# A diffusion layer: three token blocks normed in place ahead of the modulation weights, units in turn over the blocks

### What is the reference?

```python
def trunk_layer(x, cond, lp, layer_idx, rope, k_ctx, v_ctx):
    ...
    shift1, scale1, gate1, shift2, scale2, gate2 = ada_modulation(cond, w_ada, b_ada)   # silu(cond) @ w_ada + b_ada
    h = rmsnorm(x, n1) * (1 + scale1) + shift1
    proj = h @ w_in                                # 1024 -> 256 + 768 + 768 + 768
    xf, q, k, v = jnp.split(proj, ...)
    q = rmsnorm(q..., qg); k = rmsnorm(k..., kg)   # per head half of 64
    if rope is not None:
        q, k = apply_axial_rope(q, *rope), apply_axial_rope(k, *rope)
    if k_ctx is not None:
        k_all, v_all = concatenate([k, k_ctx]), concatenate([v, v_ctx])
    ...
    o = diff_attention(q, k_all, v_all, lam)       # two softmaxes, subtracted
    o = rmsnorm(o, subg) * (1.0 - lam_init)
    mix = jnp.concatenate([fourier_mix(xf), o], axis=-1) @ w_out
    x = x + gate1 * mix
    h2 = rmsnorm(x, n2) * (1 + scale2) + shift2
    x = x + gate2 * conv_glu(h2, w_gate, w_up, conv_w, conv_b, w_down)
    return x, k, v
```

### Which lines change?

The norm of all three blocks is made in x itself and not in a buffer of its own; x is loaded again, later, for the residual. Blocks 0 and 1 are loaded first on GpSimd's queue, ahead of the modulation weights. All squares, norms and scalings stand ahead of the first unit in the programs of their engines. Every feature group takes the blocks in turn. The five input weights have a slot each, two of them in block 0's place once it has been used. The Fourier part begins at step 8, its fold is spread over four steps, and the value tiles stand in steps 21 to 42, mostly every second one. The cached values are loaded earlier, and the waits ahead of attention stand at the steps that need them.

```diff
-        xn_r = [carve(R0 + 36864 + q * 4096, [128, 2, 512]) for q in range(4)]
...
-        xf32 = carve(R0, [128, 2, 1024])
-        u_tok = carve(R0, [128, 8, 512], BF16)
-        dfts = carve(R0 + 8192, [128, 4, 1024], BF16)
-        bS = carve(R0 + 16384, [128, 512])
-        win_slots = [carve(R0 + 61728 + i * 8192, [128, 8, 512], BF16) for i in range(3)]
+        xf32 = carve(32768, [128, 2, 1024])
+        u_tok = carve(32768, [128, 8, 512], BF16)
+        dfts = carve(40960, [128, 4, 1024], BF16)
+        bS = carve(R0 + 110880, [128, 512])
+        win_slots = [carve(o_, [128, 8, 512], BF16) for o_ in (R0 + 61728, R0 + 69920, R0 + 78112, 0, 8192)]
...
-        order = [(m, b) for b in n1_blocks for m in range(8)] + [(m, b) for m in range(8, 14) for b in range(3)]
+        order = [(m, b) for m in range(8) for b in n1_blocks] + [(m, b) for m in range(8, 14) for b in range(3)]
...
-        sq1_at = [(1, 0, 4), (1, 1, 4), (1, 2, 5), (1, 3, 5), (2, 0, 9), (2, 1, 10), (2, 2, 11), (2, 3, 12)]
-        rstd1_at = {6: 1, 13: 2}
-        h1_at = {7: (1, 0, 4), 14: (2, 0, 2), 15: (2, 2, 4)}
-        T_FOLD, T_UH, T_U, T_POS, T_PR, T_V = 18, 20, 21, (25, 27), 29, 31
-        T_END = T_V + 13
-        v_order = (8, 9, 10, 11) + tuple(range(8))
+        T_FOLD, T_UH, T_U, T_POS, T_PR = 8, 12, 13, (17, 18), 19
+        T_V = (21, 23, 25, 27, 29, 31, 33, 35, 37, 38, 40, 42)
+        T_END = NU + 3
+        v_order = (8, 9, 0, 1, 10, 11) + tuple(range(2, 8))
...
-            for q in range(4):
-                sumsq1(0, q)
+            for i in range(3):
+                for q in range(4):
+                    sumsq1(i, q)
             ada_part(1, wa0[0:4], d_wa0[0:4], 6)
             ada_part(0, wa0[4:8], d_wa0[4:8], 7)
...
-            for q in range(4):
-                square_x(0, q)
-            rstd_of(0)
+            for i in range(3):
+                for q in range(4):
+                    square_x(i, q)
+                rstd_of(i)
...
             h_on_act(0, 0, 4)
+            h_on_act(1, 0, 4)
+            h_on_act(2, 0, 4)
...
-                    h.tensor_tensor(out=xn_r[q], in0=x[b][:, 2 * q:2 * q + 2, :], in1=rstd1[i].unsqueeze(1).to_broadcast([128, 2, 512]), op=ALU.mult).then_inc(xn_ok, 1)
-                    if i > 0:
-                        h_on_dve(i, q)
+                    xq = x[b][:, 2 * q:2 * q + 2, :]
+                    h.tensor_tensor(out=xq, in0=xq, in1=rstd1[i].unsqueeze(1).to_broadcast([128, 2, 512]), op=ALU.mult).then_inc(xn_ok, 1)
...
             norm1(0, 0, 4)
+            norm1(1, 0, 4)
+            norm1(2, 0, 4)
             ada_mods(0, 1)
...
-            for q in range(4):
-                h_on_dve(0, q)
+            for i in range(3):
+                for q in range(4):
+                    h_on_dve(i, q)
...
+            for q in range(4):
+                h.dma_start(out=x[0][:, 2 * q:2 * q + 2, :], in_=xT[:, 0, 2 * q:2 * q + 2, :]).then_inc(d_x[0][q], 16)
+            for q in range(4):
+                h.dma_start(out=x[1][:, 2 * q:2 * q + 2, :], in_=xT[:, 1, 2 * q:2 * q + 2, :]).then_inc(d_x[1][q], 16)
             for qq in range(4):
                 h.dma_start(out=wa0[qq], in_=w_ada[4 + qq]).then_inc(d_wa0[qq], 16)
             for qq in range(4):
                 h.dma_start(out=wa0[4 + qq], in_=w_ada[qq]).then_inc(d_wa0[4 + qq], 16)
             load_win(0)
+            h.dma_start(out=ropeT, in_=c_rope).then_inc(d_rope, 16)
             load_win(1)
...
             load_win(2)
+            h.wait_ge(h_d, h_count(h_dve, 1, 7))
+            h.wait_ge(h_a, h_count(h_act, 1, 7))
+            load_win(3)
+            load_win(4)
+
+            def reload_x(b):
+                h.dma_start(out=x[b], in_=xT[:, b, :, :]).then_inc(d_xr[b], 16)
...
+                if t == 24:
+                    h.wait_ge(h_d, h_count(h_dve, 2, 7))
+                    h.wait_ge(h_a, h_count(h_act, 2, 7))
+                    reload_x(1)
+                if t == 35:
+                    h.wait_ge(f2_mm, 4)
+                    reload_x(2)
...
                     h.dma_start(out=wout, in_=w_out).then_inc(d_wout, 16)
+                    reload_x(0)
```

### What did one profiled run look like?

One profiled execution on the slowest core, in us unless ns is written; L12 is line 12 of the kernel. 1 busy time (PEld: TensorE's weight loads), 2 busy tenths in 40 slices (PEclk: granted clock), 3 DMA queues, 4 the chain that ended last, 5 costly groups with the idle time before them and its releaser, 6 DMA issues.

```text
span 801.5 us, 13185 instructions; the slowest of 8 cores (794.9 to 801.5 us)
## 1 busy us (share of the span) xinstructions
PE 699.6 (87%) x4522; PEld 345.4 (43%) x4522; DVE 380.2 (47%) x678; ACT 359.5 (45%) x467; POOL 131.0 (16%) x180
## 2 busy tenths in 40 slices
PE   0274857899979899898989999999999999999998
PEld 0131313345545566544454434444444444444443
DVE  0214174744426665744376775555555555311111
ACT  1135645554469878887782553333333333000000
POOL 5000147443331221200003100100011000000000
PEclk9998879999999989999999999999999999999999
DMA  8995200822077544820001960323333142131111
GB/s 161 198 253 141 75 1 7 138 67 67 14 101 126 93 84 76 143 44 2 2 1 24 168 112 4 51 52 54 54 53 52 27 73 37 31 97 53 53 57 62
DMA packets 25296, 58.28 MB, mean 73 GB/s; under 512 B 5264, under 2 KB 8848, under 8 KB 24208
## 3 DMA queue, kind: packets, MB, share of 16 engines
q0 software_dynamic: 16336, 44.05, 31.5%
q1 hardware_dynamic: 8896, 13.39, 5.1%
HBM read 86.79 MB, written 9.44 MB: 120 GB/s over the span
## 4 chain that ended last, share of the span: by engine, by line
PE 64%; ACT 10%; DVE 10%; issue 8%; DMA 5%; POOL 2%; DVEq 0%; ACTq 0%; POOLq 0%
PE ps_all L826 14%; PE ps_all L777 13%; PE ps_all L788 13%; ACT arena L976 6%; PE ps_all L495 5%; DMA arena<-w_in 5%; PE ps_all L682 5%; PE ps_all L668 3%; PE ps_all L585 2%; PE ps_all L737 2%; PE ps_all L639 2%; DVE arena L1252 1%; ACT arena L888 1%; PE ps_all L583 1%; DVE arena L1078 1%
## 5 line engine op out<-in xcount | busy, mean ns | idle before, releaser
L976 ACT ACTIVATE arena<-ps_all 128x1024 bf16<-128x1024 f32 x156 | 150.8, 1027 | 32.1 <-PE ps_all L669 31.7
L826 PE MATMUL ps_all<-arena 128*128 128x512 bf16 x528 | 114.1, 379 | 0.0
L777 PE MATMUL ps_all<-arena 128*128 128x512 bf16 x504 | 112.4, 379 | 1.1 <-DVE arena L1265 1.1
L788 PE MATMUL ps_all<-arena 128*128 128x512 bf16 x504 | 112.4, 379 | 0.8 <-DVE arena L1323 0.8
L495 PE MATMUL ps_all<-arena 128*128 128x512 bf16 x336 | 89.6, 413 | 17.3 <-DVE arena L1088 8.7
L682 PE MATMUL ps_all<-arena 128*128 128x129 bf16 x1248 | 100.0, 226 | 5.4 <-DVE arena L1185 3.1
L682 PEld LDWEIGHTS ps_all<-arena 128*128 128x128 bf16 x1248 | 74.0, 100 | 40.4 <-issue 39.5
L826 PEld LDWEIGHTS ps_all<-arena 128*128 128x128 bf16 x528 | 51.6, 98 | 62.4 <-issue 0.3
L777 PEld LDWEIGHTS ps_all<-arena 128*128 128x128 bf16 x504 | 49.2, 98 | 60.8 <-issue 1.6
L788 PEld LDWEIGHTS ps_all<-arena 128*128 128x128 bf16 x504 | 49.2, 98 | 60.5 <-issue 1.2
L668 PE MATMUL ps_all<-arena 64*128 64x512 bf16 (+1 forms) x168 | 60.6, 376 | 13.5 <-ACT arena L976 9.8
(11 more groups left out here) (149 smaller groups left out, 805.7 us busy)
## 6 DMA issues: line engine op xcount, KB each, us to landing
arena<-w_ada POOLq DMA_DIRECT2D x24, 512.0 KB, 8.9
yT<-arena SPq DMA_DIRECT2D x24, 256.0 KB, 2.0
arena<-w_gate POOLq DMA_DIRECT2D x22, 256.0 KB, 3.9
arena<-w_up POOLq DMA_DIRECT2D x22, 256.0 KB, 4.6
arena<-w_down POOLq DMA_DIRECT2D x8, 704.0 KB, 7.9
arena<-w_in POOLq DMA_DIRECT2D x5, 1024.0 KB, 40.0
arena<-xT POOLq DMA_DIRECT2D x8, 512.0 KB, 52.5
arena<-xT SPq DMA_DIRECT2D x4, 512.0 KB, 18.6
```

The source lines that it names most:

```text
L777: ins = h.matmul(bank(ffn_bank(f, b)), wg(f)[:, k, :], hT[:, k, b * 512:(b + 1) * 512], start=(k == 0), stop=(k == 7))
L788: ins = h.matmul(bank(ffn_bank(f, 3 + b)), wu(f)[:, k, :], hT[:, k, b * 512:(b + 1) * 512], start=(k == 0), stop=(k == 7))
L826: ins = h.matmul(bank(down_bank(j)), wd[d_][:, f, :], uT[:, f, b * 512:(b + 1) * 512], start=(f == 0), stop=(f == NFC - 1))
L976: h.activation(out=E.rearrange("p c n -> p (c n)"), in_=ps_all[:, pr[0] * 512: pr[0] * 512 + 1024], func=AF.Exp, scale=0.125).then_inc(e_o ...
```

### How fast was the old version?

| | |
|---|---|
| device time, median of 3 (range) | 803.99 us (799.83 to 878.92) |
| profiled execution, its own time | 802.55 us |
| its span, slowest of 8 cores | 801.5 us (794.9 to 801.5) |
| TensorE busy | 699.6 us (87%) |
| VectorE, ScalarE, GpSimd busy | 380.2, 359.5, 131.0 us |
| chain that ended last | PE 64%, ACT 10%, DVE 10%, issue 8%, DMA 5% |

### Did it help?

The kernel now needs 1.1% less time.

The changed kernel takes 793.62 us (median of 4 runs, 793.22 to 794.02) against 803.63 us in the runs beside it: ratio 0.989, 95% interval 0.986 to 0.993. One of the four runs beside it, 878.92 us, fell in a slower state of the chip and is not in the ratio; the other three have a median of 803.27 us. The changed kernel is faster by 9.7 us where 24 were forecast: that is 1.1%, within the 2% to which the forecast gave a chance of 0.16, and outside its range. The first scores of attention start 10.2 us earlier than before.

What follows compares the result with a forecast made beforehand. Before attention, weight transfers bound the first 46.3 us, then norms between units held TensorE back. First projection near 59 us plus 145 us (57, 75, 10, 3) starts attention near 204, 24 earlier: 804 less 24 is 780 us, range 767 to 791.

Steps and rivals of the forecast that it cites:

- Two more blocks ahead of the weights: Head: 4.2 MB loaded before the weights at 332 GB/s costs 12.6 us, so the first projection starts near 59 us.
- The first 21 steps: First projection to first value tile: units about 2.5 us each, Fourier extras about 10, slow clock about 3; 65.5 us.
- Value steps at 4.76 us: Before attention: 12 steps with a value tile, at the spacing of two such steps before the change, 57 us together.
- Attention and the rest keep their length: From attention on: no change in length, since the three reloads of x fall where transfer engines are mostly idle.
- The strongest way to the other side: Before attention: early loads well under 332 GB/s and units needing 3.5 us lose 20 us or more; time about 801 us.

### Why the forecast had the direction and missed the size

The main cause of the measured outcome: norming all blocks ahead of the first unit, with the loads and weight slots that go with it, shortens the stretch of the units that the norms used to interrupt from 81.4 to 50.5 us, 31 us; 15 of that are given back by a later first projection, and some 5 more by the new order of the units and the new Fourier and value steps, in which the fold (GpSimd's preparation of the Fourier input) holds up the Fourier part; 9.7 us are left (803.27 to 793.62 us, ratio 0.989). With the norms moved, but the order of units and the Fourier and value steps of before, the kernel took 789.05 us and its attention started at 212.4 us; before, that was 227.6, and in the changed kernel 217.4. So the gain is the norms', and the rest of the change, as built, took 5 us of it. With the new order kept and its fold moved to steps where GpSimd was idle, it took 785.23 us, 3.8 us less than with the old order. But with the old order, too, TensorE waits for the fold (2.50 us), so what the order itself is worth was not separated.

Term by term, the forecast was 24 us of gain by a sum that put the start of attention at 204 us; it was 217.4. The first four terms below were low by 2.1, 5.8, 1.3 and 4.3 us, which is this difference.

- *Two more blocks ahead of the weights, 4.2 MB at 332 GB/s, delay the first projection by 12.6 us to near 59.* Size nearly right, cause half right: 61.05 us. That the size came out is in part luck. With these loads left out the first projection still started at 59.92 us, and with VectorE's small operations for lambda (the factor of the second softmax) put behind the norms but the loads kept at 61.26; with both it started at 50.84 us and the kernel took 783.18 us. The forecast had counted transfers alone. The 12 norms, 13.7 us on VectorE and begun only after the last of 12 squares, because these lambda operations stand ahead of them, are a second chain. In the changed kernel it ended at 52.7 us, ahead of the transfers; without the two blocks' loads the third block landed 5.6 us later, the norms ended at 58.6 us, and this chain held the start.
- *The first 21 steps, at 2.5 us each with 10 us of Fourier work and 3 us for a slow clock, take 65.5 us.* This is the step that failed most. They took 71.3 us (first projection at 61.05, first value tile at 132.3). That the change spreads the fold was counted as help, and the sum had no term for a wait on it. But the fold's parts, 1.26 us each, stand in steps 8 to 11 between GpSimd's casts and products for the rotation; the first Fourier matmul waits 5.0 us for them, and the next eight matmuls run at a granted clock of 0.50, the 1.2 GHz level, and take 3.59 us and not 1.90. With nothing changed but the fold's place, in steps 4 to 7, where GpSimd was idle, the kernel took 785.23 us, within the forecast's range of 767 to 791, and attention started at 208.7, 8.7 us earlier. There these steps took 62.4 us (61.3 to 123.7), within the 65.5 of the forecast: the stall and its clock cost more than the 5.8 us by which the term was low.
- *Value steps at 4.76 us, the units between them at 2.5.* Right: 12 steps with a value tile and 9 plain units were put at 79.5 us and took 80.8 (132.3 to 213.1), though the program has 11 such steps, 10 plain units and one value tile alone.
- *Nothing between the last unit and attention.* Left out of the sum without a reason, 4.3 us: the last units' logarithm, exponential, product and rotation run one after another while TensorE waits (213.1 to 217.4, with 3.1 us of it in one wait for VectorE).
- *Attention and the rest keep their length.* Nearly: attention with the output projection took 196.3 us and not 194.5. What that comes from was not tried; the feed-forward part kept its 379 us.

The forecast gave its reading of the waits before as evidence too: 30.8 us of TensorE's idle time ended with a square for a norm, "part of it before the first projection". It was most of it, 26.1 us; only 4.7 us lay between the units, and there TensorE waited longer, 11.7 us, for the scalings of the same norms. So the cause was read rightly, from a row that mostly shows something else.

The strongest way to the other side had named two things, slow early loads and units at 3.5 us. Neither came: the first projection came 14.8 us later, close to the forecast, and the units kept their pace except at the fold.

The Trainium skill, page "TensorE: Matmul & The Clock Gate", section "Wait — 56ns, not 53.3ns?", gives 426.7 ns from start to start of matmuls with 512 columns while the array is cold and 215.7 ns once it is warm. The trace agrees within about 3%: in the chain of the changed kernel, eight such matmuls last 3.52 us at a granted clock of 0.50 (440 ns each) and 1.74 us at 1.00 (217 ns each).

### What carries over to other kernels?

Before a load is taken for the price of an earlier start, list every chain that ends at the first useful instruction: here leaving out the loads alone made the kernel 2.0 us faster, letting the norms begin earlier alone 0.3, and both together 10.4. And look at what the change to one chain does to the other: without the two loads the third landed later, and the norms with it. When work is spread over the steps of an in-order engine, look at what stands between its pieces and who waits for the last one: in steps where GpSimd was idle the same fold made TensorE wait for nothing. When stages are re-timed by a sum, count the drain at the seam to the next stage too.

### What was not expected of the hardware?

A wait of 5.0 us on TensorE cost more than itself: the granted clock fell to 0.50 behind it, and moving the fold, which removed that wait, brought attention forward by 8.7 us. On all eight cores of the changed kernel that wait is 5.0 us.

The first 64 matmuls after the long head took 16.46 us (257 ns each) and not the 217 ns of later ones, 2.6 us more in all, near the 3 us that the forecast had put in for a slow clock at the start. But the profile gives a granted clock of 1.00 there, so what slowed them stays open.

Leaving out two of the three early block loads made the third land later, not earlier: the last square of block 2, which SyncE's queue loads, began at 27.38 us and not at 21.75. The weight loads on GpSimd's queue, which turn float32 into bfloat16 on the way, then ran beside it from the start, and from 10 to 20 us the transfers moved 211 GB/s and not 303, with the 16 engines busy all the time in both (DMA share 1.02 and 0.99). That transfers from SyncE and GpSimd interleave on the same 16 engines is what the Trainium skill says (page "DMA: Bandwidth & Descriptors", section "Issuing engines are not separate DMA queues"), and the trace agrees: block 2's loads, on a queue of their own, were slowed by 5.6 us by what the other queue carried.
